# Cached attention of a hybrid decoder: two copies of the transposed latent keys, rope keys transposed by VectorE, linear-attention states in a ring of 16, a new order of the pieces inside a unit

## Chip, cores and metric

The kernel runs on one core of a Trainium2 chip. The metric is the time of one execution on the device, in microseconds (us), given as the median of several runs; smaller is better. The profiler's names for the engines are used: PE is TensorE, DVE is VectorE, ACT is ScalarE, POOL is GpSimd and SP is SyncE.

## What is computed

One step of a two-layer decoder for a prompt of 512 tokens and a group of 8 sequences with 4 new tokens each. Every layer projects its input, runs three mixers side by side (a state-space scan, a gated linear attention "GLA", and a latent attention "MLA" over a paged cache of 4096 past tokens), joins them and applies a gated feed-forward block. What the change touches is GLA and the part of MLA that reads the cache:

```python
def _gla_scan(q, k, v, log_a, s0):            # in chunks
    b = jnp.cumsum(gc, axis=1)
    o = jnp.einsum("bihk,bhkv->bihv", qc * jnp.exp(b), s)
    decay = jnp.exp(jnp.where(causal, b[:, :, None] - b[:, None, :], -jnp.inf))
    att = jnp.einsum("bihk,bjhk,bijhk->bijh", qc, kc, decay)
    o = o + jnp.einsum("bijh,bjhv->bihv", att, vc)
    s = s * jnp.exp(b[:, -1])[..., None] + jnp.einsum("bjhk,bjhv->bhkv", kc * jnp.exp(b[:, -1:] - b), vc)

def _mla_attend(q_lat, q_rope, kv, kr, t_past):
    s = jnp.einsum("bqhr,bkr->bhqk", ql, kv) + jnp.einsum("bqhd,bkd->bhqk", qr, kr)
    p = jax.nn.softmax(s * MLA_SCALE, axis=-1)
    return jnp.einsum("bhqk,bkr->bqhr", p, kv)
```

A cached row has a latent part of 128 numbers (`kv`) and a rope part of 32 numbers (`kr`). All of it is computed in fp32.

## The kernel before

A layer is a row of stages, each a block with one instruction stream per engine, written out by hand and tied together by semaphores. The stage that the change edits, lines 1626 to 2325, runs once per layer: from 387.8 us to some 567 us in layer 0 and from 1503.6 us in layer 1 of the profiled execution, followed by a short merge of the partial results.

**The cached attention** is done in 16 units `u` a layer, two for each sequence; a unit is 2048 past tokens. POOL gathers a unit's latent rows (128 partitions of 16 tokens by 128) and rope rows (128 partitions of 16 tokens by 32) with two indirect DMAs into one of four slots (`gather`, line 2283); the gather of unit u+3 waits until `latents(u-1)` has freed its slot. A unit then goes through these pieces:

- `across(u, c)` on PE (line 1803): four 128x128 transposes into one of three PSUM banks. The pieces c = 0 to 3 are the latent keys, c = 4 the rope keys, and `PROBS` the probabilities of the unit before.
- `keep(u, c)` on ACT (line 1997): copies the transposed piece from PSUM to SBUF; from unit 1 on it waits for `scores(u-1)`, because there is one copy `kvT` and one `krs`. `keep_probs` on DVE (line 2178) does the same for the probabilities.
- `scores(u)` on PE (line 1822): 4 matmuls of 512 columns with the latent keys and 16 of 128 columns with the rope keys, into one bank.
- `own_max(u)` on DVE (line 2185), then `exps(u)` on ACT (line 2005), then `across(u, PROBS)`, `keep_probs(u)`, `latents(u)` on PE (line 1836: 16 matmuls) and `kept_output(u)` on ACT (line 2012).

**GLA** is spread over the same units, five token tiles `j`: in even units 2 to 10 `tokens`, `updates` (PE), `decays` (ACT), `times_queries` and `states` (DVE), and `times_keys` and `keys_by_chunk` (POOL); in odd units 3 to 11 `attention` and `outputs` (PE), `spread`, `differences` and `bounded` (DVE). Each engine has a `linear_first(u)` and a `linear_second(u)` that say which of them stand at two places of a unit. The state after each of 32 chunks of 16 tokens has its own place in `gS` (33 x 64 columns). Units 12 to 15 carry the norm of GLA (`sums_of_squares` on PE, `squares` and `factors` with two table loads on ACT, `normed` on DVE) and the attention of the new tokens (`new_scores`, `new_shifted`, `new_exps`, `new_probs`, `new_outputs`).

The order of a unit is that of these loops:

```python
# PE                              # ACT                          # DVE
across(u, 0..2)                   keep(u, 1), keep(u, 2)         keep_probs(u - 1)
across(u - 1, PROBS)              linear_first(u)                linear_first(u)
linear_first(u)                   keep(u, 3), keep(u, 4)         own_max(u)
across(u, 3), across(u, 4)        kept_output(u - 1)             linear_second(u)
latents(u - 1)                    linear_second(u)
linear_second(u), scores(u)       keep(u + 1, 0), exps(u)
```

## Time and profile before

| what | us |
|---|---|
| median of 3 runs (lowest, highest) | 2287.06 (2268.31, 2287.9) |
| the profiled execution: span from first to last instruction | 2289.5 |
| PE busy with matmuls in it | 2071.9 (90%) |
| DVE, ACT, POOL busy | 922.8, 812.9, 675.7 |
| from the first to the last `own_max` of the stage, layer 0 | 403.23 to 561.41 |
| the same, layer 1 | 1520.98 to 1678.47 |

A window from one `own_max` to the next is taken as one unit below: of unit 1, 2, 3, 4, 5, then units 10 and 11, 12 and 13 together, then unit 14. The profile is of one execution, on the slowest (here the only) core. A matmul row counts as busy to its modelled end, which overlaps the start of the next. "PEclk" in a row is the clock that the chip granted to TensorE in that stretch, as a share of 2.4 GHz; it has two levels, 1.00 and 0.50. A row of the timeline has the start, the length, the engine, the line, the operation, what it writes and reads, how many instructions are merged in it, and in brackets how long the engine had stood idle before and what ended that.

### The profile page before, as it was taken

To read this page: it belongs to the slowest core of one execution; us is meant where nothing else is said; L and a number is where in the kernel's file an instruction comes from. 1 tells how busy PE (TensorE), PEld (TensorE's weight loads), DVE (VectorE), ACT (ScalarE), POOL (GpSimd) and SP (SyncE) were. 2 spreads that over 40 slices of the span, in tenths; PEclk is the share of its full clock that TensorE was granted. 3 is DMA by queue.
4 is the path that set the end of the run, shared out by engine and by line. 5 is a ranking of instruction groups with operands and counts; after the bars stand their busy time and mean duration, and the time that the engine had idled before them with its cause. 6 is when DMAs were issued, how large, how long until landed. Compare 5 with 4: busy or idle time off the path is not lost. (4 is left out here: it accounts for less than half of the span.)

```text
span 2289.5 us, 40259 instructions
## 1 busy us (share of the span) xinstructions
PE 2071.9 (90%) x16945; PEld 1868.6 (82%) x16945; DVE 922.8 (40%) x1454; ACT 812.9 (36%) x1503; POOL 675.7 (30%) x364
## 2 busy tenths in 40 slices
PE   4998897897899999989989998979979999999997
PEld 4996664775888999989979866657769899999996
DVE  4422534533243333335436046354332433333455
ACT  4433323444242222233354332344523322222434
POOL 0341101530322434333323211044203233433441
PEclk8997886888799999999999968768979999999999
DMA  4231003334211232222043210043323112322221
GB/s 159 77 63 39 7 5 104 122 117 148 70 56 56 75 107 76 74 96 83 29 125 86 32 31 1 24 161 116 123 81 100 56 56 75 109 73 88 74 83 40
DMA packets 175545, 177.19 MB, mean 77 GB/s; under 512 B 47822, under 2 KB 156022, under 8 KB 171092
## 3 DMA queue, kind: packets, MB, share of 16 engines
q1 hardware_dynamic: 168124, 132.58, 19.0%
q0 software_dynamic: 7168, 41.95, 5.2%
q8 instruction: 116, 1.90, 0.3%
q10 hardware_dynamic: 100, 0.46, 0.1%
q14 instruction: 37, 0.30, 0.0%
HBM read 166.11 MB, written 8.86 MB: 76 GB/s over the span
## 5 line engine op out<-in xcount | busy, mean ns | idle before, releaser
L314 POOL TENSOR_TENSOR w_low<-ring,w_high 128x1024 fp32r<-128x1024 f32 x120 | 289.9, 2416 | 625.7 <-ACT w_high L310 506.7
L310 ACT ACTIVATE w_high<-ring 128x1024 fp32r<-128x1024 f32 x166 | 175.5, 1057 | 498.2 <-PE ps L333 412.9
L333 PE MATMUL ps<-x_high,w_high 128*128 128x272 f32 x1408 | 294.5, 291 | 9.3 <-PEq L2357 9.3
L333 PE MATMUL ps<-x_high,w_low 128*128 128x272 f32 x1408 | 292.6, 289 | 0.0
L333 PE MATMUL ps<-x_low,w_high 128*128 128x272 f32 x1408 | 292.5, 289 | 0.0
L333 PEld LDWEIGHTS ps<-x_high,w_high 128*128 128x128 f32 x1408 | 223.1, 190 | 9.7 <-issue 9.7
L333 PEld LDWEIGHTS ps<-x_low,w_high 128*128 128x128 f32 x1408 | 223.7, 190 | 0.0
L333 PEld LDWEIGHTS ps<-x_high,w_low 128*128 128x128 f32 x1408 | 222.8, 190 | 0.0
L2729 DVE TENSOR_SCALAR arena<-arena,parb 128x560 f32<-128x560 f32 x44 | 84.3, 1916 | 280.5 <-ACT arena L2677 280.5
L314 POOL TENSOR_TENSOR w_low_in<-ring,w_high 128x1024 fp32r<-128x1024 f32 x46 | 110.3, 2398 | 235.4 <-ACT w_high L310 235.4
L2840 DVE TENSOR_TENSOR hidden_low<-big,hidden_high 128x544 fp32r<-128x544 f32 x88 | 121.5, 1385 | 142.4 <-ACT hidden_high L2786 142.4
L2794 POOL TENSOR_TENSOR w_low<-ring,w_high 128x512 fp32r<-128x512 f32 x88 | 116.3, 1325 | 175.4 <-ACT w_high L2785 175.4
L2802 PE MATMUL ps<-hidden_high,w_high 128*128 128x272 f32 x704 | 148.5, 293 | 16.0 <-DVE hidden_low L2840 12.2
L2802 PE MATMUL ps<-hidden_low,w_high 128*128 128x272 f32 x704 | 148.1, 292 | 0.0
L2802 PE MATMUL ps<-hidden_high,w_low 128*128 128x272 f32 x704 | 148.1, 292 | 0.0
L333 PE MATMUL ps<-x_high_in,w_high 128*128 128x272 f32 x672 | 139.5, 289 | 0.0
L333 PE MATMUL ps<-x_high_in,w_low_in 128*128 128x272 f32 x672 | 139.1, 288 | 0.0
L333 PE MATMUL ps<-x_low_in,w_high 128*128 128x272 f32 x672 | 138.6, 288 | 0.0
L2802 PEld LDWEIGHTS ps<-hidden_high,w_high 128*128 128x128 f32 x704 | 112.9, 192 | 17.8 <-POOL w_low L2794 12.7
L2003 ACT ACTIVATE xc<-ps 128x512 f32<-128x512 f32 x128 | 72.6, 598 | 120.0 <-PE ps L1819 120.0
L2802 PEld LDWEIGHTS ps<-hidden_high,w_low 128*128 128x128 f32 x704 | 112.8, 192 | 0.0
L2802 PEld LDWEIGHTS ps<-hidden_low,w_high 128*128 128x128 f32 x704 | 112.8, 192 | 0.0
(434 smaller groups left out, 3973.2 us busy)
## 6 DMA issues: line engine op xcount, KB each, us to landing
ring<-in_ffn_w_up SPq DMA_DIRECT2D x44, 1024.0 KB, 5.4
ring<-in_ffn_w_down SPq DMA_DIRECT2D x20, 1024.0 KB, 5.1
ring<-in_w_in SPq DMA_DIRECT2D x18, 1024.0 KB, 5.3
ring<-in_w_out SPq DMA_DIRECT2D x8, 1024.0 KB, 5.3
ring<-in_ple_w_gate SPq DMA_DIRECT2D x8, 1024.0 KB, 5.2
big<-in_state_ssm SPq DMA_DIRECT2D x16, 256.0 KB, 4.1
out_ssm_sample<-big SPq DMA_DIRECT2D x4, 1024.0 KB
arena<-in_x_prompt SPq DMA_DIRECT2D x1, 2048.0 KB
```

The lines of the kernel that those rows point to most:

```text
L310: act.activation(wh[:, i % 2], ring[:, n % RING, :, c0:c0 + P], ACT.Copy).then_inc(s_high, 1)
L314: pool.tensor_tensor(low[:, i % 2], ring[:, n % RING, :, c0:c0 + P], wh[:, i % 2].bitcast(F32), ALU.subtract).then_inc(s_low, 1)
L333: last = pe.matmul(ps[:, b + h, 0:HALF], w[:, i % 2, k, :], x[:, k, h * HALF:(h + 1) * HALF], start=(k == 0 and x is x_high and w is wh), ...
L2003: act.activation(dst, ps[:, tbank(u, c), :], ACT.Copy).then_inc(s_ka, 1)
L2729: dve.tensor_scalar(c2, ab[:, i, 0:AO], pcol(0), pcol(3), ALU.mult, ALU.add)
L2794: pool.tensor_tensor(wld[:, s % 4], down_slot(LD_DOWN + i)[:, r_], whd[:, s % 4].bitcast(F32), ALU.subtract).then_inc(s_wl, 1)
L2802: last = pe.matmul(ps[:, 2 * m + h, 0:HALF], w[:, s % 4, m * P:(m + 1) * P], x[:, s % 4, h * HALF:(h + 1) * HALF], start=(k == 0 and w is ...
L2840: dve.tensor_tensor(hl[:, s % 4], hT[:, k], hh[:, s % 4].bitcast(F32), ALU.subtract).then_inc(s_hl, 1)
```

## The change

- **Rope keys.** The fifth piece of `across` and `keep` is gone. DVE transposes the 128x512 rope rows in 32x32 blocks, SBUF to SBUF, in one instruction a unit (`rope_keys`), and `scores(u)` waits for it between its latent and its rope matmuls. As the blocks are transposed inside 32 partitions each, the rope matmuls write 4 runs of 32 columns of the bank in place of 128 in a row.
- **Two copies.** `kvT` has one set of four tiles for even and one for odd units; `keep(u, c)` waits for `scores(u-2)` in place of `scores(u-1)`. The room comes from `gS`, now a ring of 16 states; `states` waits for `outputs` of earlier tiles before it writes over one.
- **Order.** PE: `linear_first` stands ahead of `across(u-1, PROBS)`, and `linear_second` ahead of `latents(u-1)`. ACT: `kept_output(u-2)` follows `exps(u-1)`, where `kept_output(u-1)` stood behind the last `keep`. DVE: `rope_keys`, `linear_first`, `keep_probs(u-1)`, `linear_second`, `own_max(u)`; `states` moves from `linear_first` to `linear_second`, as does `differences` in units 3, 5 and 7.

The order of POOL's and SP's instructions is the same as before.

```diff
-            gS = xcr[:, 0:33 * 64].rearrange("p (c v) -> p c v", v=64)
+            gS = xcr[:, 0:16 * 64].rearrange("p (c v) -> p c v", v=64)
-            kvT = xcr[:, 2112:4160].rearrange("p (c m) -> p c m", c=4)
+            kvT = [[xcr[:, 1024 + 512 * c:1536 + 512 * c] for c in range(4)],
+                   [xcr[:, 3072:3584], xcr[:, 3584:4096], hst[:, :], mlaw[:, 1536:2048]]]
...
                     def scores(u):
                         b = u // 2
-                        e.wait_ge(*kept(u, 4))
+                        e.wait_ge(*kept(u, 3))
...
+                        e.wait_ge(s_rk, u + 1)
                         for t in range(4):
                             for c in range(4):
-                                last = pe.matmul(ps[32 * c:32 * c + 32, B_S, t * P:(t + 1) * P], qbd[:, b, t, :],
-                                                 krs[:, c, :], start=False, stop=True, skip_group_check=True)
+                                dst = ps[32 * c:32 * c + 32, B_S, :].rearrange("p (q r) -> p q r", q=4)
+                                last = pe.matmul(dst[:, :, 32 * t:32 * t + 32], qbd[:, b, t, :], krs4[:, c, :].rearrange(
+                                    "p (q r) -> p q r", q=4), start=False, stop=True, skip_group_check=True)
...
                         for c in range(3):
                             across(u, c)
+                        linear_first(u)
                         across(u - 1, PROBS)
-                        linear_first(u)
                         across(u, 3)
-                        across(u, 4)
+                        linear_second(u)
                         latents(u - 1)
-                        linear_second(u)
                         scores(u)
...
                     for u in range(1, NU):
-                        for c in range(1, 3):
-                            keep(u, c)
+                        keep(u, 0)
+                        exps(u - 1)
+                        if u >= 2:
+                            kept_output(u - 2)
+                        keep(u, 1)
+                        keep(u, 2)
                         linear_first(u)
                         keep(u, 3)
-                        keep(u, 4)
-                        kept_output(u - 1)
                         linear_second(u)
-                        if u + 1 < NU:
-                            keep(u + 1, 0)
-                        exps(u)
...
+                    def rope_keys(u):
+                        e.wait_ge(s_kv[u % KV], L * KV_LAYER[u % KV] + 32 * (u // KV + 1))
+                        if u:
+                            e.wait_ge(s_sc2, u)
+                        dve.transpose(krs, kr_flat[u % KV]).then_inc(s_rk, 1)
...
                     for u in range(1, NU):
+                        rope_keys(u)
+                        linear_first(u)
                         keep_probs(u - 1)
-                        linear_first(u)
+                        linear_second(u)
                         own_max(u)
-                        linear_second(u)
```

PE in unit 4, an even one, before: L1819 are transposes (`ring` keys, `arena` probabilities), L1738 and L1739 `tokens`, L1842 `latents`, L1752 `updates`, L1828 and L1832 `scores`.

```order
L1819 MATMUL ps<-cst,ring 128x128 x12
L1819 MATMUL ps<-cst,arena 128x128 x4
L1738 MATMUL ps<-cst,big 128x128 x2
L1739 MATMUL ps<-cst,arena 128x128
L1819 MATMUL ps<-cst,ring 128x128 x8
L1842 MATMUL ps<-big,mlaw 32x128 x16
L1752 MATMUL ps<-big 32x64 x32
L1828 MATMUL ps<-xc,qls 32x512 x4
L1832 MATMUL ps<-arena,qbd 32x128 x16
```

The same unit on PE now; the lines are numbered two further on behind `scores`.

```order
L1819 MATMUL ps<-cst,ring 128x128 x12
L1740 MATMUL ps<-cst,big 128x128 x2
L1741 MATMUL ps<-cst,arena 128x128
L1819 MATMUL ps<-cst,arena 128x128 x4
L1819 MATMUL ps<-cst,ring 128x128 x4
L1754 MATMUL ps<-big 32x64 x32
L1844 MATMUL ps<-big,mlaw 32x128 x16
L1828 MATMUL ps<-xc,qls 32x512 x4
L1834 MATMUL ps<-arena,qbd 32x4x32 x16
```

The tokens stand ahead of the probabilities, the updates ahead of the latents, and four of the twenty transposes of keys are gone.

PE in unit 5, an odd one, before: L1764 is `attention`, L1776 and L1788 are `outputs`.

```order
L1819 MATMUL ps<-cst,ring 128x128 x12
L1819 MATMUL ps<-cst,arena 128x128 x4
L1764 MATMUL ps<-cst,arena 128x4 x16
L1819 MATMUL ps<-cst,ring 128x128 x8
L1842 MATMUL ps<-ring,mlaw 32x128 x16
L1776 MATMUL ps<-big 64x128 x4
L1788 MATMUL ps<-arena,xc 64x4x16 x8
L1828 MATMUL ps<-xc,qls 32x512 x4
L1832 MATMUL ps<-arena,qbd 32x128 x16
```

The same unit on PE now; `hst` and `mlaw` hold two tiles of the second copy of the keys.

```order
L1819 MATMUL ps<-cst,ring 128x128 x12
L1766 MATMUL ps<-cst,arena 128x4 x16
L1819 MATMUL ps<-cst,arena 128x128 x4
L1819 MATMUL ps<-cst,ring 128x128 x4
L1778 MATMUL ps<-big 64x128 x4
L1790 MATMUL ps<-arena,xc 64x4x16 x8
L1844 MATMUL ps<-ring,mlaw 32x128 x16
L1828 MATMUL ps<-xc,qls 32x512 x2
L1828 MATMUL ps<-hst,qls 32x512
L1828 MATMUL ps<-mlaw,qls 32x512
L1834 MATMUL ps<-arena,qbd 32x4x32 x16
```

The attention stands between the first three pieces of keys and the probabilities, and the outputs come ahead of the latents.

DVE in units 4 and 5 before: L2182 is `keep_probs`, L2133 `times_queries`, L2143 `states`, L2188 and L2190 `own_max`, L2162 `spread`, L2117 and L2125 `differences` and `bounded`.

```order
L2182 COPY mlaw<-ps 128x512
L2133 TENSOR_TENSOR arena<-arena,big 128x2048
L2143 SCALAR_TENSOR_TENSOR xc<-xc,big,ps 128x64 x8
L2188 TENSOR_REDUCE big<-ps 128x1
L2190 TENSOR_SCALAR big<-big 128x1
L2182 COPY mlaw<-ps 128x512
L2162 TENSOR_TENSOR big<-ps,cst 128x128 x4
L2117 TENSOR_TENSOR arena<-arena 128x2048
L2188 TENSOR_REDUCE big<-ps 128x1
L2190 TENSOR_SCALAR big<-big 128x1
L2125 TENSOR_SCALAR arena<-arena 128x2048
```

The same two units on DVE now: L2200 is `rope_keys`, L2132 `times_queries`, L2185 `keep_probs`, L2146 `states`, L2191 and L2193 `own_max`, L2165 `spread`, L2116 and L2124 `differences` and `bounded`.

```order
L2200 STREAM_TRANSPOSE arena<-ring 128x512
L2132 TENSOR_TENSOR arena<-arena,big 128x2048
L2185 COPY mlaw<-ps 128x512
L2146 SCALAR_TENSOR_TENSOR xc<-xc,big,ps 128x64 x8
L2191 TENSOR_REDUCE big<-ps 128x1
L2193 TENSOR_SCALAR big<-big 128x1
L2200 STREAM_TRANSPOSE arena<-ring 128x512
L2165 TENSOR_TENSOR big<-ps,cst 128x128 x4
L2185 COPY mlaw<-ps 128x512
L2116 TENSOR_TENSOR arena<-arena 128x2048
L2124 TENSOR_SCALAR arena<-arena 128x2048
L2191 TENSOR_REDUCE big<-ps 128x1
```

The copy of the probabilities now has the rope keys and `times_queries` or `spread` ahead of it, and `bounded` is done before the maximum.

## Rows read from the trace of the kernel before

**Rows 1.** The page's first line.

```profile
span 2289.5 us, 40259 instructions
```

**Rows 2.** Windows, layer 0: length; busy PE, PEld, DVE, ACT, POOL; PEclk; DMA; GB/s.

```profile
403.23:415.82 12.59, 8.49 (x100) 5.66 (x100) 6.10 (x9) 4.16 (x10) 8.53 (x4) 0.78 0.43 152
415.82:425.33 9.51, 8.08 (x166) 6.67 (x167) 9.14 (x15) 5.85 (x11) 2.76 (x3) 0.93 0.11 19
425.33:438.71 13.38, 12.76 (x153) 11.09 (x152) 4.61 (x9) 4.52 (x10) 8.12 (x4) 0.87 0.35 122
438.71:447.07 8.36, 7.17 (x164) 5.83 (x165) 7.12 (x14) 5.75 (x11) 2.92 (x3) 1.00 0.41 133
447.07:462.19 15.12, 14.54 (x153) 12.70 (x153) 4.62 (x9) 4.47 (x10) 7.57 (x4) 0.77 0.30 103
508.82:524.82 16.00, 14.85 (x289) 11.70 (x289) 5.03 (x14) 7.65 (x18) 4.00 (x4) 1.00 0.49 148
524.82:545.78 20.96, 18.33 (x233) 13.58 (x233) 6.90 (x12) 13.29 (x24) 1.89 (x2) 0.92 0.31 113
545.78:553.13 7.35, 6.25 (x105) 4.79 (x105) 1.54 (x4) 4.25 (x10) 0.00 (x0) 1.00 0.44 146
```

**Rows 3.** Timeline of unit 4, layer 0: start, length, engine, line, operation.

```profile
438.71 0.69 DVE L2188 TENSOR_REDUCE big<-ps 128x1 f32<-128x512 f32 x1 [3.99 <-PE ps L1832]
...
439.76 0.68 ACT L2009 ACTIVATE arena<-ps,big 128x512 f32<-128x512 f32 x1
...
442.11 1.92 ACT L1964 ACTIVATE arena<-arena 128x2048 f32<-128x2048 f32 x1
...
442.44 1.08 PE L1842 MATMUL ps<-big,mlaw 128*32 128x128 f32 x32
...
443.92 0.60 ACT L2003 ACTIVATE xc<-ps 128x512 f32<-128x512 f32 x1
...
444.39 0.61 ACT L2003 ACTIVATE arena<-ps 128x512 f32<-128x512 f32 x1
...
445.06 1.06 PE L1828 MATMUL ps<-xc,qls 128*32 128x512 f32 x8 [0.61 <-ACT arena L2003]
```

**Rows 4.** Timeline of unit 5, layer 0.

```profile
449.03 0.63 PE L1819 MATMUL ps<-cst,arena 128*128 128x128 f32 x4 [0.57 <-ACT arena L2009]
...
449.50 5.17 PE L1764 MATMUL ps<-cst,arena 128*128 128x4 f32 x32
...
454.71 0.88 DVE L2162 TENSOR_TENSOR big<-ps,cst 128x128 f32<-128x128 f32 x4 [4.32 <-PE ps L1764]
455.51 2.28 DVE L2117 TENSOR_TENSOR arena<-arena 128x2048 f32<-128x2048 f32 x1
...
458.23 1.09 PE L1776 MATMUL ps<-big 128*64 128x128 f32 x8
...
460.18 1.06 PE L1828 MATMUL ps<-xc,qls 128*32 128x512 f32 x8
```

**Rows 5.** Timeline of unit 1, both layers: POOL L2297 `times_keys`, DVE L2103 `decayed_queries`.

```profile
403.13 4.54 POOL L2297 TENSOR_TENSOR arena<-arena,big 128x2048 f32<-128x2048 f32 x1 [1.91 <-ACT arena L1964]
...
406.47 4.01 DVE L2103 TENSOR_TENSOR arena<-big,arena 32x544 f32<-32x544 f32 x4
...
1519.09 4.54 POOL L2297 TENSOR_TENSOR arena<-arena,big 128x2048 f32<-128x2048 f32 x1 [2.13 <-ACT arena L1964]
...
1524.68 2.95 DVE L2103 TENSOR_TENSOR arena<-big,arena 32x544 f32<-32x544 f32 x4
```

**Rows 6.** Timeline of units 13, 14 and 15, layer 0.

```profile
537.00 0.63 PE L1819 MATMUL ps<-cst,arena 128*128 128x128 f32 x4 [2.05 <-ACT arena L2009]
...
548.44 0.40 ACT L2018 ACTIVATE arena<-arena 32x256 f32<-32x256 f32 x1
...
555.65 1.93 PE L1866 MATMUL ps<-big,arena 32*32 32x128 f32 x16
```

**Rows 7.** Window of `normed` and `new_shifted`, unit 13, layer 0; columns as rows 2.

```profile
538.27:542.35 4.08, 4.08 (x34) 3.26 (x32) 3.90 (x7) 0.60 (x1) 0.00 (x0) 0.72 0.00 0
```

More of the change, by code:

```diff
@@ L1688, in build @@
             Wn = arena[0:32, 8096:8224].rearrange("p (b q) -> p b q", b=NSEQ)
-            NU, PROBS = 2 * NSEQ, 5
-            groups = [(0, c) for c in range(5)]
+            NU, PROBS = 2 * NSEQ, 4
+            groups = [(0, c) for c in range(4)]
             for u in range(1, NU):
-                groups += [(u, 0), (u, 1), (u, 2), (u - 1, PROBS), (u, 3), (u, 4)]
+                groups += [(u, 0), (u, 1), (u, 2), (u - 1, PROBS), (u, 3)]
             groups.append((NU - 1, PROBS))
@@ L1698, in kept @@
             def kept(u, c):
-                return (s_kd, u + 1) if c == PROBS else (s_ka, 5 * u + c + 1)
+                return (s_kd, u + 1) if c == PROBS else (s_ka, 4 * u + c + 1)
             def tbank(u, c):
@@ L1784, in outputs @@
                                 e.wait_ge(s_st, 1 + g)
-                                s0 = gS[:, g, :]
+                                s0 = gS[:, g % 16, :]
                             else:
@@ L1814, in across @@
                                 src = Pb[:, q * P:(q + 1) * P]
-                            elif c < 4:
+                            else:
                                 src = kv_slot[u % KV][:, 4 * c + q, :]
-                            else:
-                                src = kr_slot[u % KV][:, q, :]
                             last = pe.transpose(ps[:, tbank(u, c), q * P:(q + 1) * P], src, ident)
@@ L1895, in _ @@
                     gate()
-                    for c in range(5):
+                    for c in range(4):
                         across(0, c)
@@ L1999, in keep @@
                         e.wait_ge(s_tr, place[u, c] + 1)
-                        if u:
-                            e.wait_ge(s_sc2, u)
-                        dst = kvT[:, c, :] if c < 4 else krs.rearrange("p c m -> p (c m)")
-                        act.activation(dst, ps[:, tbank(u, c), :], ACT.Copy).then_inc(s_ka, 1)
+                        if u >= 2:
+                            e.wait_ge(s_sc2, u - 1)
+                        act.activation(kvT[u % 2][c], ps[:, tbank(u, c), :], ACT.Copy).then_inc(s_ka, 1)
                     def exps(u):
@@ L2044, in _ @@
                     gates()
-                    for c in range(5):
+                    for c in range(4):
                         keep(0, c)
                     decays(0)
-                    keep(1, 0)
-                    exps(0)
                     for u in range(1, NU):
-                        for c in range(1, 3):
-                            keep(u, c)
+                        keep(u, 0)
+                        exps(u - 1)
+                        if u >= 2:
+                            kept_output(u - 2)
+                        keep(u, 1)
+                        keep(u, 2)
                         linear_first(u)
                         keep(u, 3)
-                        keep(u, 4)
-                        kept_output(u - 1)
                         linear_second(u)
-                        if u + 1 < NU:
-                            keep(u + 1, 0)
-                        exps(u)
+                    exps(NU - 1)
+                    kept_output(NU - 2)
                     kept_output(NU - 1)
@@ L2142, in states @@
                                 e.wait_ge(s_st, 1 + g)
-                                dve.scalar_tensor_tensor(out=gS[:, g + 1, :], in0=gS[:, g, :],
+                                if j >= 2 and c == 0:
+                                    e.wait_ge(s_o, j - 1)
+                                if j >= 1 and c == 7:
+                                    e.wait_ge(s_o, j)
+                                dve.scalar_tensor_tensor(out=gS[:, (g + 1) % 16, :], in0=gS[:, g % 16, :],
                                                          scalar=gat[:, g:g + 1], in1=u3[:, c, :],
@@ L2220, in linear_first @@
                             times_queries(j)
-                            states(j)
                         if u in (3, 5, 7, 9, 11):
                             spread(j)
-                        if u in (3, 5, 7):
-                            differences(j + 2)
                         if u == 13:
@@ L2237, in linear_second @@
                             bounded(1)
+                        if u in (2, 4, 6, 8, 10):
+                            states(j)
                         if u in (3, 5, 7):
+                            differences(j + 2)
                             bounded(j + 2)
```

10 lines of the change are left out of this document (6 added, 4 removed).

## The prediction

> **What bounds the kernel now.** I read the windows first, one unit at a time, then the timelines of an even and an odd unit. The change reaches 15 units and a start in each of two layers, some 316 us of a span of 2289.5 us [rows 1]; the rest of the program keeps its instructions. Inside the stage no engine is full. In unit 4 PE is busy 7.17 us of 8.36, in unit 5 14.54 of 15.12 [rows 2]. So an even unit is a chain over several engines and an odd one is nearly PE alone, and each has to be walked by itself.
>
> An even unit, counted from the start of its maximum at 438.71: the exponential starts 1.05 us later, then ACT runs without a pause through two copies, the token copies and `decays` (1.92 us at 442.11), then the fourth and fifth copy; the fifth ends at 445.00. PE stood idle 0.61 us for it and starts the scores at 445.06; 2.01 us later comes the next maximum, at 447.07 [rows 3, 2]. So ACT's queue sets the even units, and PE's transposes don't.
>
> An odd unit: PE waits 0.57 us for the exponential, transposes the probabilities, runs `attention` from 449.50 and everything else behind it without a stop [rows 4]. The clock falls in this stretch: 0.87 is granted over unit 3 and 0.77 over unit 5, against 1.00 in unit 4 [rows 2]. Unit 3 takes 13.38 us and unit 5 15.12, with the same work: a longer stay at 1.2 GHz costs 1.74 us. Of the eight odd units 3 to 9 in both layers three are like unit 3 and five like unit 5.
>
> **The change, part by part.** Times below are counted at full clock where rows have it.
>
> *The price of a rope transpose.* No row shows one. DVE reads 512 numbers a partition from PSUM in 0.69 us [rows 3], which I take; it passes 2048 in 2.28 us [rows 4], the upper bound, and half of the first, 0.35 us, the lower one. The Trainium skill says in "Vector Engine (DVE) Microarchitecture Reference", section 3.8, that the transposing front end sustains one element per cycle per lane; by that my estimate for 512 elements is about 0.55 us, and the sum would not move, as no row of this case shows the operation. At 0.69 us it ends 1.7 us after the maximum began, before the probabilities are there, so in most units it is hidden. The rope matmuls write runs of 32 columns; `outputs` already writes four runs of 16 with each matmul, and I cost that at nothing.
>
> *Even units 4, 6, 8.* The fifth copy goes: 444.39 less 443.92 is 0.47 us of ACT's queue [rows 3]. `kept_output`, now between the exponential and the second copy, fills a gap that ACT spent waiting for token transposes; I count 0.45. On DVE `times_queries` (2.28 us, the size of the row in rows 4) now stands ahead of `keep_probs`: some 0.95 for the maximum and its scaling (the exponential starts at 1.05), to 1.65 with the rope keys, to 3.95, and the copy ends at 4.65. `latents` (0.9 of issue, 1.08 with its tail [rows 3]) ends at 5.6, and the scores still wait for ACT until 5.9. Slack 0.3. Six units: 2.7 us.
>
> *Unit 2.* It takes 9.51 us because `differences` and `bounded` of the next tile stand behind its maximum and `decays` waits for them. They now stand ahead of it, under PE's work in unit 1. Then unit 2 is like unit 4, 7.9: 1.6 us, twice 3.2.
>
> *Odd units 3 to 9.* `attention` now fills the wait for the exponential: 0.57 us and the 0.16 by which the transposes would otherwise overlap, 449.50 against the end at 449.66 [rows 4]. The fifth piece saves another 0.47, the step from 449.03 to 449.50. The new order has one new wait: `outputs` needs `spread`, which starts 0.18 after the attention and takes 0.88 [rows 4], while PE has two groups of transposes, 0.9, to do: it stands 0.2. `differences` and `bounded` (3.5 us) run under `outputs` (1.95, from 458.23 to 460.18), `latents` and the scores. Gain 0.73 + 0.47 - 0.2 = 1.0, eight times: 8.0 us.
>
> *Units 10 and 11.* 16.00 us now [rows 2]. Unit 11 gains 1.0 as the others; in unit 10 `updates` covers the wait for `keep_probs`, 0.5. Twice: 3.0 us.
>
> *Unit 1.* Here a rule speaks against the change. `decayed_queries` moves ahead of `keep_probs(0)` and could start 1.9 us earlier. But in layer 0 its four multiplications took 4.01 us while POOL's `times_keys` ran to 407.67, and 2.95 us in layer 1, where POOL had ended at 1523.63 [rows 5]. So DVE stood some 1.06 us of the 1.20 that they lay together. The Trainium skill says in "SBUF — State Buffer", section "Who interferes with whom", that a DVE instruction with two SBUF inputs and a GpSimd one that reads SBUF exclude each other for the whole instruction; these rows agree. Without it the end would come 1.9 us earlier in layer 0 and the sum would be 1.9 larger. By the rows the four end at 410.5 as before, but `latents(0)`, which PE did under this wait, now comes behind it, at the half clock (granted 0.78 over the unit [rows 2]): 1.8 us lost. In layer 1 the multiplications start at 1523.63 and not 1524.68, 1.05 gained, less 0.9 for `latents`: 0.2. Together -1.6 us.
>
> *Units 12 to 15.* In unit 13 PE waits 2.05 us for an exponential that sits behind ACT's table loads [rows 6]; `new_scores` now fills that. But `normed` and `new_shifted`, 3.90 us of DVE [rows 7], now stand ahead of `keep_probs`, and in unit 12 `sums_of_squares` ahead of `latents`. Net 0.2 a layer, bounds -2 and +2: 0.4. In unit 14 PE's `new_probs` stands ahead of the probabilities and waits for an exponential of ACT (0.40 at 548.44 [rows 6]) behind two copies: the probabilities go at 3.8 us after the maximum, not at 2.0 as in unit 5, and the unit takes 8.05, not 7.35 [rows 2]. In unit 15 `new_outputs` (1.93 [rows 6]) covers the wait, 0.2 gained. Together -0.5 a layer, -1.0.
>
> The second copy of the keys and the ring cost nothing: their waits are on pieces one or two units old. The gathers start behind `latents`, 0.9 us earlier or later than now, more than two units ahead of use.
>
> Sum: 2.7 + 3.2 + 8.0 + 3.0 - 1.6 + 0.4 - 1.0 = 14.7 us. The profiled span would be 2274.8; it lies 2.4 us above the median of the runs, so the forecast is 2287.1 - 14.7 = 2272.4 us, -0.6%.
>
> **The rivals.**
>
> *The clock falls less.* The odd units' stretch of transposes and attention becomes a microsecond shorter. If all odd units stay at 1.2 GHz no longer than unit 3, five times 1.74 = 8.7 us more come off: 2263.7. For it: the same work has both lengths. Against it: PE's work between two falls hardly changes.
>
> *PE bounds every unit.* If the 0.73 of waiting and 0.47 of transposes were saved in all 30 units, 36 us: 2251. Against it speaks the 0.61 us that PE waits for ACT in unit 4.
>
> *The clock falls more: slower.* Units 2, 4, 6, 8, 10, 11, 14 and 15 run at full clock now, most of them whole [rows 2]. The new order puts transposes, short matmuls and waits of 0.7 to 1.7 us for DVE together in them, and `latents` and scores at the end. If each falls once, 16 times 1.74 = 27.8 us: 2300. From nine such falls on the change is a loss.
>
> *The rope transposes are slow.* At 2.28 us they push `times_queries` and `keep_probs` 1.6 back: 1.4 in units 2, 4, 6, 1.7 in unit 8, 0.4 in unit 10, 1.6 in unit 13, 0.6 in unit 15, 17 us in two layers: 2289, nothing gained.
>
> **How the numbers follow.** Chances: the forecast 0.47 (2264 to 2280 by itself), a lighter clock 0.20, PE-bound 0.10, a heavier clock 0.13, slow transposes 0.10. A measurement of this kernel tells about 1% from no change; the marks are 2264.2 and 2309.9 us. Faster by over 1%: all of PE-bound, two thirds of the lighter clock, a fifth of the forecast: 0.33. Slower by over 1%: a half of the heavier clock: 0.07. Within 1%: 0.60. The range runs from the PE-bound case, 2250, to the heavier clock, 2300.
>
> **What would show it.** Right: windows of unit 4 near 7.9 us with PE's scores waiting for ACT; unit 2 near 7.9; unit 3 near 12.4; units 10 and 11 near 14.5; unit 14 longer than 7.35; in layer 0 a first `decayed_queries` over 3 us long; a STREAM_TRANSPOSE row of 0.5 to 0.8 us. Wrong: scores that wait for DVE in even units, a granted clock under 1.00 in units 4 or 14, or units 4 and 3 as long as before.

## Result and profile after

The change makes the kernel 1.5% faster: 2252.0 us (median of 4 runs, 2241.9 to 2253.1) against 2287.5 us of the kernel before in the same runs, a ratio of 0.985 with a 95% interval from 0.982 to 0.988. The forecast was 2272.4 us. Measured once more later, the changed kernel took 2253.1 us (0.987, from 0.984 to 0.990). So the sign was right, and the forecast gain was less than half of what came.

The page of the kernel after, beside [rows 1]: its span, and the busy time of each engine.

```profile
span 2250.1 us, 40003 instructions
...
PE 2038.4 (91%) x16817; PEld 1839.5 (82%) x16817; DVE 948.1 (42%) x1486; ACT 791.3 (35%) x1471; POOL 673.7 (30%) x364
```

The 128 transposes of the rope keys have left PE (16945 matmuls less 16817), and ACT's copies went with them, while DVE is busy 25 us longer. The windows of the kernel after, layer 0, answer to [rows 2]: units 1, 2, 3, 4, 5, then 7, then 10 and 11, 12 and 13 together, then 14; columns as there.

```profile
398.54:411.94 13.40, 8.59 (x96) 6.04 (x96) 11.05 (x12) 3.39 (x8) 6.38 (x4) 0.75 0.11 27
411.94:419.67 7.73, 6.98 (x160) 5.26 (x160) 6.73 (x13) 5.13 (x10) 3.22 (x3) 1.00 0.39 155
419.67:431.82 12.15, 12.15 (x149) 11.01 (x150) 7.00 (x11) 3.75 (x9) 8.17 (x5) 0.86 0.32 110
431.82:439.56 7.74, 7.05 (x160) 5.29 (x160) 6.45 (x13) 5.13 (x10) 2.37 (x3) 1.00 0.59 185
439.56:451.79 12.23, 12.19 (x149) 10.98 (x150) 6.64 (x10) 3.76 (x9) 7.81 (x5) 0.86 0.26 101
...
459.53:470.20 10.67, 10.62 (x149) 9.52 (x149) 3.65 (x11) 3.76 (x9) 7.83 (x5) 1.00 0.30 115
...
489.73:505.34 15.61, 14.48 (x281) 11.18 (x281) 6.43 (x15) 6.44 (x16) 4.51 (x5) 1.00 0.63 194
505.34:525.30 19.96, 17.59 (x225) 12.65 (x226) 8.12 (x14) 12.08 (x22) 1.89 (x3) 0.91 0.41 153
525.30:533.23 7.93, 5.70 (x101) 4.38 (x102) 2.20 (x4) 3.63 (x9) 0.00 (x0) 1.00 0.28 92
```

The odd units are the news. A unit's length times its granted clock is taken here as what it would take at full clock, and is called its walk; the rest of the length is lost to the clock and is called its loss. Units 3 and 5 before give 13.38 x 0.87 and 15.12 x 0.77, 11.64 us both times [rows 2]: one walk, two losses, 1.74 and 3.48. After, unit 5 gives 12.23 x 0.86 = 10.52 with a loss of 1.71, and unit 7 runs whole at 1.00, in 10.67. Over the eight odd units 3 to 9 of both layers the walk went from 93.0 to 84.3 us and the loss from 22.6 to 10.3. Both fell; the forecast had counted the first alone.

The timeline of unit 5 in the kernel after answers to [rows 4] (start, length, engine, line, operation).

```profile
440.44 0.71 DVE L2200 STREAM_TRANSPOSE arena<-ring 128x512 f32<-128x512 f32 x1
...
440.79 3.63 PE L1766 MATMUL ps<-cst,arena 128*128 128x4 f32 x32
...
444.29 0.64 PE L1819 MATMUL ps<-cst,arena 128*128 128x128 f32 x4
444.46 0.88 DVE L2165 TENSOR_TENSOR big<-ps,cst 128x128 f32<-128x128 f32 x4 [3.31 <-PE ps L1766]
...
445.40 1.28 PEld L1778 LDWEIGHTS ps<-big 128*64 128x64 f32 x8 [0.28 <-DVE big L2165]
445.40 1.69 PE L1778 MATMUL ps<-big 128*64 128x128 f32 x8
```

`attention` took 5.17 us before and takes 3.63 now: it starts without a wait behind the unit's own three groups of transposes, and still at full clock. What runs at 1.2 GHz now is `outputs` behind it (1.69 for its first eight matmuls, 1.09 before). The probabilities' transposes at 444.29 wait for nobody.

Where the time went, both layers together. The stage is taken from its gate matmul to the last matmul of the merge that follows it: 396.7 us before, 368.4 after, both layers summed.

| part | forecast, us off | measured, us off |
|---|---|---|
| odd units 3 to 9 | 8.0 | 21.0 (8.7 of the walk, 12.3 of the clock) |
| units 4, 6, 8 | 2.7 | 4.2 |
| unit 2 | 3.2 | 3.6 |
| units 10 and 11 | 3.0 | 1.8 |
| start and unit 1 (gate to second maximum) | -1.6 | -3.1 |
| units 12 and 13 | 0.4 | 4.4 |
| units 14 and 15 | -1.0 | -2.2 |
| behind the last maximum | 0 | -1.3 |
| the stage | 14.7 | 28.3 |

The row for units 12 and 13 and the one for 14 and 15 hold for this pair of profiles alone. Over units 12 to 15 the three profiles of the kernel before have 76.1, 76.2 and 76.2 us, and the two of the changed kernel 73.9 and 76.2: in the second nothing was gained there.

The spans differ by 39.4 us, so 11.1 lie in stages that the change doesn't touch; more on them below.

### The profile page after: what moved, and what is told of

Its sections match the earlier page's. It is cut to its first block and busy times, and to the rows that moved or that the text cites. A ratio compares the mean times of both kernels' runs of the same rounds, so it can differ in the third digit from the quotient of the medians.

```text
span 2250.1 us, 40003 instructions
## 1 busy us (share of the span) xinstructions
PE 2038.4 (91%) x16817; PEld 1839.5 (82%) x16817; DVE 948.1 (42%) x1486; ACT 791.3 (35%) x1471; POOL 673.7 (30%) x364
## 5 line engine op out<-in xcount | busy, mean ns | idle before, releaser
L2740 DVE TENSOR_SCALAR arena<-arena,parb 128x560 f32<-128x560 f32 x44 | 84.5, 1921 | 273.3 <-ACT arena L2688 273.3
L2796 ACT ACTIVATE w_high<-ring 128x512 fp32r<-128x512 f32 x88 | 55.5, 631 | 157.5 <-PE ps L2813 157.5
```

Source lines behind the costliest of these rows:

```text
L2740: dve.tensor_scalar(c2, ab[:, i, 0:AO], pcol(0), pcol(3), ALU.mult, ALU.add)
L2796: act.activation(whd[:, s % 4], down_slot(LD_DOWN + i)[:, r_], ACT.Copy).then_inc(s_wh, 1)
```

## Experiments

First the change was taken apart, by undoing one piece and by doing one piece alone. The columns of the table are: the median, its ratio to the kernel before in the same runs with the 95% interval, the stage over both layers, and of the odd units 3 to 9 of both layers the walk (length times granted clock, from the windows) and the loss.

| kernel | us | ratio | stage | walk | loss |
|---|---|---|---|---|---|
| before (three profiles) | 2287.5 | 1 | 396.7, 396.7, 399.6 | 93.0, 93.0, 92.9 | 22.6, 22.5, 24.2 |
| after (two profiles) | 2252.0 | 0.985 | 368.4, 368.7 | 84.3, 84.5 | 10.3, 8.5 |
| e1: after, rope keys by PE again | 2260.5 | 0.989 [0.984, 0.994] | 372.2 | 87.2 | 10.3 |
| e2: before, rope keys by DVE | 2275.7 | 0.995 [0.992, 0.997] | 395.5 | 89.8 | 23.7 |
| e3: after, probabilities first | 2280.3 | 1.000 [0.997, 1.003] | 390.2 | 91.2 | 17.1 |
| e4: before, PE's swap alone | 2257.8 | 0.988 [0.983, 0.993] | 372.5 | 86.5 | 13.5 |
| e5: after, wait kept idle | 2253.9 | 0.986 [0.981, 0.990] | 374.8 | 89.7 | 13.4 |
| e7: before, swap and rope by DVE | 2256.1 | 0.986 [0.982, 0.990] | 365.4 | 83.5 | 10.3 |
| e9: after, attention cut in two | 2239.5 | 0.981 [0.978, 0.984] | 356.9 | 75.8 | 0.0 |

(e9 moves work from odd to even units, so its walk is not to be compared with the others.)

**e1_order_only.** The new order and the two copies, with the rope keys as a fifth piece of PE and ACT.

```diff
                         across(u, 3)
+                        across(u, 4)
...
                         keep(u, 3)
+                        keep(u, 4)
...
-                        rope_keys(u)
```

> The changed order and the two copies of the latent keys, but the rope keys go through PE and ACT again (a fifth piece in every unit). Theory 'wait': TensorE's stay at 1.2 GHz in odd units was long because PE stood idle ahead of the probabilities; attention now fills that wait, so the stays remain as short as in the changed kernel, and only the fifth pieces come back: 30 units by 0.47 to 0.6 us, 14 to 18 us over the changed kernel, 2266 to 2270 us; units 3 to 9 sum to 98 to 102 us over both layers (94.6 in the changed kernel, 115.6 in the one before). Theory 'length': the stay is long because the stretch of transposes and attention ahead of the outputs is long; the fifth piece brings part of the long stays back, units 3 to 9 sum to 106 or more, 2275 to 2284 us. Theory 'phase': the stays follow no edit; no order between these runs.

Measured: 2260.5 us; the walk grows by 2.9 us and the loss is 10.3 as after, if unevenly spread: units 3 and 9 run whole at 1.00, unit 5 at 0.76. A longer stretch of transposes by itself did not bring the long stays back on the whole; "length" in the form stated here falls. The price over the changed kernel was 8 us by the medians, 3.8 of it in the stage, and not 14 to 18.

**e2_rope_only.** The kernel before with `rope_keys(u)` ahead of `keep_probs(u - 1)` on DVE, and no fifth piece.

```diff
-                        across(u, 4)
...
-                        keep(u, 4)
...
+                        rope_keys(u)
                         keep_probs(u - 1)
```

> The kernel before, with the rope keys transposed by VectorE and nothing else of the change (one copy of the keys, the old order). Theory 'wait': the idle wait ahead of the probabilities stays, so the long stays at 1.2 GHz stay; only the fifth pieces go, 0.3 to 0.47 us in 30 units: 2273 to 2279 us, units 3 to 9 sum to 110 to 113. Theory 'length': the stretch ahead of the outputs is 0.94 us shorter at 1.2 GHz, so most stays get shorter: 2260 to 2268 us, units 3 to 9 under 104.

Measured: 2275.7 us, and the loss of the odd units is where it was, 23.7 us. The stage gains only 1.2 us; the rest of the 0.5% lies outside it. The walk is 3.2 us shorter and units 4, 6 and 8 are 2.4, but unit 2 grows by 4.1, to 11.5 us a layer at a clock of 0.85. Alone, the rope keys on DVE are worth little.

**e3_probs_first.** The changed kernel with PE's old order at one place.

```diff
-                        linear_first(u)
                         across(u - 1, PROBS)
+                        linear_first(u)
```

> The changed kernel with PE's probabilities ahead of linear_first again (attention, tokens and the new tokens' pieces behind them). The wait for the exponential is back in every odd unit: 0.73 us eight times, 6 us. Theory 'wait': the long stays at 1.2 GHz come back with it, another 9 to 12 us: 2266 to 2270 us. Theory 'length': the stretch has the same instructions, so only the 6 us: 2257 to 2260 us.

Measured: 2280.3 us, no longer to be told from the kernel before; the stage is 21.8 us longer than after. Of that 13.7 us are in the odd units 3 to 9, 6.9 of them walk and 6.8 clock. The timeline of its unit 5 shows the wait and what stands behind it.

```profile
445.86 0.63 PE L1819 MATMUL ps<-cst,arena 128*128 128x128 f32 x4 [0.57 <-ACT arena L2009]
446.32 3.63 PE L1766 MATMUL ps<-cst,arena 128*128 128x4 f32 x32
...
450.93 1.92 PE L1778 MATMUL ps<-big 128*64 128x128 f32 x8 [0.48 <-DVE big L2165]
```

PE now stands twice, 0.57 us for ACT's exponential and 0.48 for DVE's `spread`, as nothing of the unit is left between attention and outputs but one group of transposes. PE is not busy for 0.60 to 1.06 us of each of the eight units, 6.9 in all, and for at most 0.05 in the changed kernel. So taking the waits out of the odd units is what the swap is worth in walk.

**e4_swap_only.** The kernel before with the same one edit the other way round.

```diff
-                        across(u - 1, PROBS)
                         linear_first(u)
+                        across(u - 1, PROBS)
```

> The kernel before with one edit: linear_first ahead of the probabilities on PE. Theory 'wait': 0.73 us eight times and the long stays (five by 1.74), 15 us off: 2270 to 2274 us. Theory 'length': the same instructions, so 6 us off: 2280 to 2283 us.

Measured: 2257.8 us, the largest surprise. One moved line gives 24.2 of the 28.3 us of the stage: 6.5 of the walk and 9.1 of the clock in the odd units 3 to 9, and 6.1 in units 12 to 15. The windows of its odd units 3 to 9, layer 0, show no long loss any more:

```profile
418.42:430.96 12.54, 12.54 (x153) 10.91 (x152) 4.52 (x9) 4.45 (x10) 8.56 (x4) 0.86 0.39 140
439.03:451.72 12.69, 12.69 (x153) 11.01 (x154) 4.52 (x8) 4.47 (x10) 8.04 (x4) 0.87 0.37 136
459.80:472.49 12.69, 12.69 (x153) 11.02 (x153) 2.52 (x9) 4.47 (x10) 7.83 (x4) 0.87 0.37 131
480.39:492.43 12.04, 12.04 (x148) 10.39 (x147) 2.33 (x9) 4.44 (x10) 3.95 (x4) 0.86 0.46 165
```

All four are at 0.86 or 0.87, where three of four stood at 0.77 before, and PE is busy in the whole of each.

**e5_wait_kept.** The changed order, with the wait put back as idle time.

```diff
+                        if u in (3, 5, 7, 9):
+                            e.wait_ge(s_ex2, u)
                         linear_first(u)
```

> The changed kernel, in its own order, but PE waits for the exponential ahead of attention in units 3, 5, 7 and 9, so that the wait is idle as before and only the order is changed. Theory 'wait' (the idle time ahead of the light instructions makes TensorE stay at 1.2 GHz for longer): units 3 to 9 go from 47.3 to some 54 us a layer, as with the probabilities first, and the time to 2264 to 2270 us. Theory 'order' (what counts is that attention stands ahead of the probabilities, at full clock): only the idle 0.73 us comes back, 47.3 to 50.2 us a layer, 2256 to 2260 us.

Measured: the odd units 3 to 9 take 51.5 us a layer, between the two marks, each of them 12.9 at a clock of 0.87. The walk is 5.4 us longer over eight units, 0.67 each, which is about the wait: PE is not busy for 0.48 us of each. The loss is 13.4 us: one step of 1.7 in each unit, where the changed kernel has two units without any. So with the idle time the last two whole units are gone, but the losses of 3.5 aren't back, which "wait" needed. The end-to-end time, 2253.9, lies under both expectations and can't be told from the changed kernel: the stage is 6.4 us longer, what lies outside it 6.6 shorter.

**e7_swap_rope.** The kernel before with the edits of e2 and e4 together.

> The kernel before with two edits: linear_first ahead of the probabilities on PE, and the rope keys transposed by VectorE; one copy of the keys and the old order of ACT and VectorE. If the two copies and the order of the other engines bring nothing of their own: as the changed kernel, 2250 to 2256 us, the stage 366 to 370 us over both layers. If the rope keys gain only with the two copies and the new order of ACT: as with the swap alone, 2257 to 2262 us, the stage 371 to 375.

Measured: 2256.1 us, the stage 365.4, 3 us under the changed kernel's 368.4; walk 83.5 and loss 10.3. So one copy of the keys and the old order of ACT and DVE do as well here: the two copies, the ring of states and the moves on ACT and DVE brought nothing that shows. Swap (24.2) and rope keys (1.2) sum to 25.4 alone and give 31.3 together. The walks of the odd units add up, 3.2 and 6.5 alone against 9.5 together; most of the excess is their loss, which rose by 1.1 and fell by 9.1 alone and fell by 12.3 together. Why it does is not shown, and one step of 1.7 differs between executions of one kernel (below).

**Where the clock falls.** The next run cut the stretch of transposes and attention itself.

**e9_split.** Half of `attention` goes behind `updates`, one unit earlier.

```diff
                         if u in (3, 5, 7, 9, 11):
-                            attention(j)
+                            attention(j, 1 if j < PT else None)
...
                         if u in (2, 4, 6, 8, 10):
                             updates(j)
+                        if u in (2, 4, 6, 8):
+                            attention(j, 0)
```

> The changed kernel with the first half of attention (16 of 32 matmuls of 4 columns) moved behind the updates of the even unit before, for the four tiles of 128 tokens. Theory 'stretch': TensorE falls to 1.2 GHz in odd units because transposes and attention stand there in one long stretch; with half of it gone no unit from 3 to 9 has a stay at 1.2 GHz, odd units go from 12.2 to 8.7 to 9 us, even units grow by 1.6 to 1.9, 5 us a layer are gained: 2240 to 2244 us. Rival: the stays don't depend on how the light work is cut; odd and even units change by the 1.8 us moved, 2250 to 2255 us, or more where even units now fall too.

Part 0 is the first 8 of the 16 matmuls of a tile, without a semaphore; each of them is two records of the profile, by which the expectation counts. Measured: 2239.5 us, against 2253.1 of the changed kernel on the same chip. Windows of units 2, 3, 4, 5 and 7, layer 0:

```profile
406.79:418.63 11.84, 10.35 (x176) 8.01 (x176) 8.14 (x14) 5.14 (x10) 5.71 (x6) 0.86 0.44 139
418.63:427.58 8.95, 8.90 (x133) 7.80 (x134) 7.25 (x11) 3.76 (x9) 7.09 (x3) 1.00 0.28 114
427.58:436.49 8.91, 8.66 (x176) 7.21 (x176) 6.46 (x15) 5.14 (x10) 2.32 (x4) 1.00 0.43 149
436.49:446.93 10.44, 10.39 (x147) 9.21 (x146) 8.80 (x10) 4.36 (x10) 10.14 (x4) 1.00 0.38 129
...
455.75:464.63 8.88, 8.83 (x133) 7.73 (x133) 5.89 (x11) 3.76 (x9) 8.28 (x5) 1.00 0.42 149
```

No unit from 3 to 9 is under 1.00, in either layer. The seven units 3 to 9 take 140.1 us over both layers in the changed kernel and 129.0 here: 11.1 less, and 10.3 is what the clock cost. For these units "stretch" stands and its rival falls; in e10 and e12 below, which have the same cut, all eight odd units are whole too. But unit 2, which now holds half of unit 3's attention, grows from 15.5 to 20.7 us over both layers, and in layer 0 the clock falls in it (11.84 at 0.86). Over units 2 to 9 the cut saves 5.9 us; the other 5.6 of the 11.5 by which the stage is shorter lie in places where it changes nothing.

Unit 5 is an exception at 10.44 with a full clock, as are units 3 and 5 of layer 1 (10.48, 10.45). DVE holds it: the timeline shows its `differences` (L2120, 2.28 us elsewhere [rows 4]) beside POOL's two multiplications.

```profile
437.20 4.54 POOL L2312 TENSOR_TENSOR arena<-arena,big 128x2048 f32<-128x2048 f32 x1
...
441.00 4.76 DVE L2120 TENSOR_TENSOR arena<-arena 128x2048 f32<-128x2048 f32 x1
...
441.70 1.90 POOL L2321 TENSOR_TENSOR big<-arena,cst 128x1024 f32<-128x1024 f32 x1
...
445.79 1.23 DVE L2128 TENSOR_SCALAR arena<-arena 128x2048 f32<-128x2048 f32 x1
```

POOL's second ends at 443.60, and 2.28 us after that is 445.88, about where `differences` ends.

**Mending the places that got worse.** Four runs put back or moved what the changed kernel loses at the start and in the tail.

**e6_u1_tail.** The old order in unit 1 and in units 13 to 15.

```diff
-                        linear_first(u)
+                        if u != 14:
+                            linear_first(u)
                         across(u - 1, PROBS)
+                        if u == 14:
+                            linear_first(u)
                         across(u, 3)
-                        linear_second(u)
+                        if u > 1:
+                            linear_second(u)
                         latents(u - 1)
+                        if u == 1:
+                            linear_second(u)
...
-                        linear_first(u)
+                        if u not in (1, 13, 15):
+                            linear_first(u)
                         keep_probs(u - 1)
+                        if u in (1, 13, 15):
+                            linear_first(u)
```

The first part is PE's, the second DVE's.

> The changed kernel with the old order in unit 1 (latents ahead of tokens, keep_probs ahead of decayed_queries) and in the tail (keep_probs ahead of linear_first on VectorE in units 13 and 15, PE's new_probs behind the probabilities in unit 14). By the steps of the prediction unit 1 gets 1 to 2 us shorter in a layer (from the gate matmul to the second maximum 29.6 to 28), units 13 to 15 2 to 3 us (from 26.8 and 28.7 to 24 to 26), together 5 to 9 us: 2243 to 2248 us. Rival: the stays at 1.2 GHz move with the new order, and what one unit gains another loses: 2250 to 2256 us.

Measured: both places did as the steps said. Gate to second maximum is 28.4 us in both layers (29.6 in the changed kernel), twelfth to last maximum 34.7 (36.0 and 37.9). But the loss of the odd units 3 to 9 rose from 10.3 to 17.2, three of the eight now at 0.75, and the stage gained 1.4 us net. The 2246.8 us (0.983, from 0.978 to 0.988) lie in the first range but can't be told from the changed kernel, and the windows show what the rival says.

**e8_best.** The old order in units 13 to 15; `decays` behind the fourth copy in units 2 to 8; at the stage's start `decayed_queries` ahead of `differences(0)`, and `bounded(0)` and `decays(0)` inside unit 1.

> The changed kernel with the old order in units 13 to 15, decays behind the fourth copy in ACT's queue in units 2 to 8, and at the start of the stage decayed_queries ahead of differences(0), while POOL does not yet multiply, with bounded(0) and decays(0) moved into unit 1. If VectorE's wait for POOL and the work of ACT are what holds these places: unit 1 falls from 13.4 to 8 to 9 us, even units by 0.2, units 13 to 15 by 2 to 3, some 14 us over both layers: 2236 to 2242 us. If the stays at 1.2 GHz move elsewhere, 2245 to 2253 us.

Measured: units 4, 6 and 8 all take 7.29 us, and DVE's four multiplications start and run free of POOL:

```profile
397.32 2.96 DVE L2107 TENSOR_TENSOR arena<-big,arena 32x544 f32<-32x544 f32 x4 [0.17 <-ACT arena L1963]
...
407.86 5.17 POOL L2316 TENSOR_TENSOR arena<-arena,big 128x2048 f32<-128x2048 f32 x1 [10.15 <-ACT arena L1968]
...
408.66 5.45 DVE L2129 TENSOR_SCALAR arena<-arena 128x2048 f32<-128x2048 f32 x1
...
415.91 0.89 PE L1819 MATMUL ps<-cst,arena 128*128 128x128 f32 x4 [3.87 <-ACT arena L2012]
...
416.24 3.31 POOL L2325 TENSOR_TENSOR big<-arena,cst 128x1024 f32<-128x1024 f32 x1
```

Unit 1 takes 10.9 us and not 8 to 9, and unit 2 now falls to a clock of 0.69 and takes 10.95. DVE's wait for POOL has only moved: `bounded` of the next tile (L2129), 1.18 us for tile 0, takes 5.45 beside `times_keys` (L2316) and ends 1.08 us behind it, and the second maximum stands behind `bounded`. PE is then idle for 3.87 us ahead of unit 2's probabilities, and its clock is at 0.69 over that unit. The stage is 362.2 us, the median 2249.3 (0.985, from 0.982 to 0.989): no gain that a measurement tells.

**e10_best_split.** e8 with the cut of e9.

> The same cut of attention in the kernel that has the old order in units 13 to 15, decays behind the fourth copy and decayed_queries ahead of POOL's multiplication. 'Stretch': 5 us a layer under that kernel's stage of 181 us, 2236 to 2242 us. Rival: 2247 to 2252 us as it was without the cut.

Measured: 2248.5 us (0.984, from 0.981 to 0.987). Units 3 to 9 are whole again, but unit 2 pays:

```profile
413.64:429.79 16.15, 12.36 (x161) 10.08 (x162) 6.52 (x15) 4.76 (x9) 7.78 (x6) 0.58 0.32 97
```

16.15 us at a clock of 0.58, against 11.84 at 0.86 in e9 and 7.73 at 1.00 in the changed kernel. The cut puts half of an attention into a unit that had lost its clock in e8 already. Over units 2 to 9 it saves 0.6 us here (160.5 in e8, 159.9).

**e12_split_tail.** e9 with the old order in units 13 to 15.

> The changed kernel with the cut attention and, besides, the old order in units 13 to 15 alone (keep_probs ahead of linear_first on VectorE in 13 and 15, PE's new_probs behind the probabilities in 14). If that order's gain is of the chain and not of the clock: from the twelfth to the last maximum 34.7 us a layer, as it was with it before, in place of 36.5 to 36.7: 2235 to 2237 us. Rival: a stay at 1.2 GHz moves into another unit of the tail, 2239 to 2242 us.

Measured: the tail is 34.8 and 34.7 us, as said, and the stage 353.8, the shortest of all. The time is 2244.7 us (0.984, from 0.980 to 0.987), on another chip, and not shorter than e9's: its stage starts at 388.6 us, e9's at 378.6, behind the same instructions at a mean clock of 0.84 and 0.87. Which of e9 and e12 is faster stays open; e9 is the fastest measured.

**e11_after_again, e13_before_again, e14_before_third.** Both kernels once more, unchanged.

> The changed kernel itself once more, on the chip of the two others, for a base to hold them against. If its stays at 1.2 GHz are the same whatever the run, units 3 to 9 sum to 47.3 us a layer again and the time is 2250 to 2254 us; if they are by chance, the sums differ by steps of 1.7 us.

> The kernel before, profiled once more. If the long stays belong to its order: units 3 to 9 sum to 57 to 59 us a layer again, with at least two units over 14.9 us in each layer. If they fall by chance: some layer sums to 54 us or less, or to over 60. The stage starts at 387.8 us again if the slower start belongs to the program, at 379 to 384 if it is chance.

> The same kernel a third time, with the same marks: 57 to 59 us a layer and a start at 387.8 us if both belong to the program; sums and starts that differ between the three profiles if they fall by chance.

Measured for the changed kernel: 45.7 and 47.3 us a layer, clock losses 8.5 us in place of 10.3: one unit more is whole. For the kernel before: 56.9 and 58.6, then 58.6 and 58.6 us a layer. The windows of its second profile, units 3, 5, 7, 9, layer 0:

```profile
418.42:431.78 13.36, 12.74 (x153) 10.87 (x152) 4.62 (x10) 4.51 (x10) 8.09 (x4) 0.87 0.40 143
440.12:455.22 15.10, 14.53 (x153) 12.64 (x154) 4.62 (x8) 4.46 (x10) 7.57 (x4) 0.77 0.37 135
463.57:477.06 13.49, 12.92 (x153) 11.21 (x153) 2.62 (x8) 4.46 (x10) 7.57 (x4) 0.87 0.33 114
485.26:500.25 14.99, 13.86 (x148) 11.97 (x147) 2.41 (x8) 4.47 (x10) 3.66 (x3) 0.77 0.34 125
```

Unit 7 took 13.49 us here and 15.09 in the execution read first, so which unit loses twice is chance. That five or six of eight do came in all three: 22.6, 22.5 and 24.2 us. The start is chance: the stage began at 387.8, 381.6 and 385.5 us before, at 382.3 and 381.6 after. So of the 11.1 us outside the stage most is the one profile that was read: without the stage the three executions of before take 1892.8, 1884.0 and 1887.8 us, the two of after 1881.7 and 1881.1. What remains, 2 to 3 us over the lowest of before, was not looked into. Over all sixteen profiles this part runs from 1872.9 (e9) to 1892.8 us (before).

## Why the prediction was right and wrong

**Odd units 3 to 9: half right, and the failed step.** The step that failed is the one that held the clock's share in the odd units constant, so that the sum had nothing for it; it measured 12.3 us. The term "Gain 0.73 + 0.47 - 0.2 = 1.0, eight times: 8.0 us" is the walk, and the walk measured 8.7. Attention does fill the wait, and the new wait for `spread` came as small as the 0.2 that was said: the weight loads of `outputs` stand 0.28 us for it, and `outputs` starts 0.06 us after `spread` ends. What failed is what the term left out. The prediction put "a longer stay at 1.2 GHz costs 1.74 us" five times into its first rival and kept it out of the sum with "PE's work between two falls hardly changes". It changes where it counts: the loss fell by 12.3 us, more than the 8.7 of that rival, as two of the eight units don't fall at all now. e4 and e3 show which edit does it: the swap on PE takes 9.1 of the loss off the kernel before, and giving it back costs 6.8. e9, e10 and e12 show that the falls in these units hang on the stretch of transposes and attention: with half of the attention matmuls in the unit before, none of the 24 odd units falls.

How the swap shortens the stays is open. The timelines show attention at full clock now (5.17 us before, 3.63 after), but e3 has 3.63 too with the old order and a loss of 17.1, so this alone doesn't explain the drop from 22.6 to 10.3. How much of it is the missing wait and how much the order is bounded by e5 (13.4 with the wait) and e3 (17.1 with wait and old order), no closer, and two executions of one kernel differ by a step of 1.7 as well.

**Even units 4, 6, 8: right in kind.** The chain ends where it was said to: the timeline of unit 4 after shows the scores waiting 0.24 us for ACT. `latents` waits 0.20 for DVE, where a slack of 0.3 was forecast, and ACT's wait hides it (compare [rows 3]).

```profile
435.06 1.96 ACT L1965 ACTIVATE arena<-arena 128x2048 f32<-128x2048 f32 x1
435.49 0.68 DVE L2185 COPY mlaw<-ps 128x512 f32<-128x512 f32 x1
...
436.23 1.08 PE L1844 MATMUL ps<-big,mlaw 128*32 128x128 f32 x32 [0.20 <-DVE mlaw L2185]
436.86 0.64 ACT L2003 ACTIVATE xc<-ps 128x512 f32<-128x512 f32 x1
...
437.56 1.07 PE L1828 MATMUL ps<-xc,qls 128*32 128x512 f32 x8 [0.24 <-ACT xc L2003]
```

7.74 us came where 7.9 was said, and 7.29 in unit 8, where `decays` of the short last tile takes ACT 0.29 us and not 1.96: 4.2 in place of 2.7. e8 shows the same from the other side: with `decays` out of the way all three take 7.29.

**Unit 2** took 7.73 where 7.9 was said (3.6 for 3.2): `differences` and `bounded` are indeed hidden in unit 1. In layer 0 of the second profile it took 9.06, behind a unit 1 of 11.72 in place of 13.40.

**The rope transposes** took 0.71 us where 0.69 was taken:

```profile
L2200 DVE STREAM_TRANSPOSE arena<-ring x32: 703/711/712, 395.5 to 1629.0; 128x512 f32<-128x512 f32 x32
```

The rival of slow transposes falls. The estimate of 0.55 us from the Trainium skill's "Vector Engine (DVE) Microarchitecture Reference", section 3.8, was too low; the runs have 0.71.

**Unit 1: right mechanism, too small.** The forecast had layer 1 as nearly free; it is as bad as layer 0: 29.6 us from the gate to the second maximum in both, where the kernel before has 28.0 and 28.1. The second profile of the changed kernel has 28.1 and 29.6. The timeline after, layer 0, beside [rows 5]:

```profile
397.65 4.53 POOL L2308 TENSOR_TENSOR arena<-arena,big 128x2048 f32<-128x2048 f32 x1 [1.91 <-ACT arena L1965]
...
400.05 4.96 DVE L2102 TENSOR_TENSOR arena<-big,arena 32x544 f32<-32x544 f32 x4
...
405.80 0.69 PE L1740 MATMUL ps<-cst,big 128*128 128x128 f32 x2 [4.23 <-DVE arena L2105]
...
406.63 1.94 PE L1844 MATMUL ps<-ring,mlaw 128*32 128x128 f32 x32
```

The four multiplications take 4.96 us beside POOL, 4.92 in layer 1, and 2.96 where e8 runs them alone; POOL's row ends at 402.18, and 2.87 after that, four times the 0.72 of one, is 405.05. This is the rule of the Trainium skill in "SBUF — State Buffer", "Who interferes with whom", that such a pair of instructions excludes each other, and the trace agrees. PE stands 4.23 us and then does `latents(0)` at 1.2 GHz (1.94 us). The step that failed is "In layer 1 the multiplications start at 1523.63 and not 1524.68": it left `times_keys` where it had been, ending 2.65 us after the first maximum, and it now ends 3.62 after it, beside the multiplications in both layers.

**Units 10 to 15: partly.** Units 10 and 11 gave 1.8 of 3.0. Unit 14 lengthened as said in layer 0 (7.93, forecast 8.05), for the reason given: PE's `new_probs` waits for ACT. In layer 1 it took 9.31 at a clock of 0.82, and in the second profile 9.42 at 0.79 and 9.31 at 0.82, which the prediction had named as a sign of being wrong. In unit 13 the wait of 2.05 [rows 6] is filled, and `normed` and `new_shifted` stand ahead of `keep_probs` (rows of the kernel after, DVE's from 516.05 on):

```profile
516.05 1.44 DVE L2174 SCALAR_TENSOR_TENSOR mixT<-mixT,par,arena 128x544 f32<-128x544 f32 x2
...
518.68 0.66 PE L1819 MATMUL ps<-cst,arena 128*128 128x128 f32 x4
...
520.74 1.91 PE L1844 MATMUL ps<-ring,mlaw 128*32 128x128 f32 x32 [0.97 <-DVE mlaw L2185]
...
528.58 0.40 PE L1861 MATMUL ps<-cst,arena 32*32 32x32 f32 x8 [1.88 <-ACT arena L2018]
```

The net of units 12 and 13 was 4.4 and not 0.4, and over units 12 to 15 nothing was left of it in the second profile; that the rest of the tail costs something is shown by e6, e8 and e12, where the old order there makes it 1.2 to 3.1 us a layer shorter.

**The other rivals.** "PE bounds every unit" gave the nearest number, 2251, for the wrong reason: PE still waits in even units. A heavier clock didn't come in the changed kernel's even units 2 to 10, all at 1.00; it came in unit 14, as said above, and it is what ate the gains of e6, e8 and e10.

## What to carry to other kernels

Before pricing a reorder on TensorE, multiply each stretch's length by its granted clock: where equal work shows unequal losses, the clock's share is as real a term as the waits. Where the clock falls in a run of transposes and 4-column matmuls, try to cut the run and move half of the matmuls into the unit before; that kernel was 0.6% faster than the changed one here (e9), but look at the units that take the half: in e10 unit 2 lost nearly all that the others gained. And try the smallest part of a large change alone: one moved line was worth 24 of 28 us.

## What was unexpected of the hardware

- Local gains can come with losses to the clock some units later: e6 saved 1.2 us a layer in unit 1 and 1.3 and 3.1 in the tails, while the odd units 3 to 9 between them, with their instructions and order unchanged, lost 6.9 us more (one profile of each).
- Identical instructions ahead of the stage took from 378.6 to 388.6 us between kernels and from 381.6 to 387.8 between executions of one kernel, with mean clocks of 0.87 and 0.84 at the two ends. A difference of 0.4% in this kernel can come from code that no edit touches.
- Some DVE instructions that met a two-input POOL one already at work ended only after it: 4.96 us in place of 2.96 and 4.76 in place of 2.28 with two inputs from SBUF, and 5.45 in place of 1.18 for the one-input `bounded` (e8). The stream transpose (0.71) and `spread`, which has one input from PSUM (0.88), lay beside such a row of POOL in unit 5 of the changed kernel and were no longer for it. Where DVE began first, POOL's row is longer: 3.31 us in place of 1.90 (e8).
